# A mixture-of-experts encoder on one core: the down weights of 24 experts a layer move to GpSimd's DMA queue

### What does this kernel compute?

```python
for l in range(DEPTH):                                   # DEPTH = 2
    h = rms_norm(x, norm_mix[l])
    ...                                                  # attention part
    x = x + merged @ w_out[l]
    x = x + hier_moe(rms_norm(x, norm_ffn[l]), ...)
return rms_norm(x, norm_final)

def expert_block(xb, e):                                 # inside hier_moe
    hid = silu(xb @ w_gate[e]) * (xb @ w_up[e])          # w_gate, w_up: 1024 x 512
    return hid @ w_down[e]                               # w_down: 512 x 1024
```

### What was edited?

The down words of 24 experts a layer (4 to 16 and 20 to 30) are asked for by GpSimd on its own DMA queue, with semaphores of their own; the gate and up words of all experts, and the down words of the others, stay with SyncE. The conditions under which a transfer may start (`down_done` of the expert that had the place) are unchanged, and TensorE waits for the same data. `weights_of` and `late_home` only move, so that both engines' programs can call them.

```diff
+DOWN_ON_POOL = [e for e in range(PLACES + 1, E - 1) if not LISTED <= e < LISTED + PLACES]
...
-TURNS_SLOT = [TURNS_MIX + TURNS_PLACE[s // 3] for s in range(RING)]
+
+
+def downs(e, place, on_pool):
+
+    return sum(place_of(d) == place and (d in DOWN_ON_POOL) == on_pool for d in range(e))
+
+
+TURNS_SLOT = [TURNS_MIX + (downs(E, s // 3, False) if s % 3 == 2 else TURNS_PLACE[s // 3]) for s in range(RING)]
...
+        pool_down_in = [sem(f"pool_down_in{i}") for i in range(PLACES)]
...
                     expert(l, e, 0)
                     expert(l, e, 1)
+                    if e in DOWN_ON_POOL:
+                        return
                     sp.wait_ge(down_done, l * E + before + 1)
-                    if before == TWICE:
-                        sp.wait_ge(twice_pe, l * 3 + 3)
                     expert(l, e, 2)
...
+                for e in DOWN_ON_POOL:
+                    pool.wait_ge(down_done, l * E + e - PLACES + 1)
+                    if e - PLACES == TWICE:
+                        pool.wait_ge(twice_pe, l * 3 + 3)
+                    if place_of(e) == LATE:
+                        pool.dma_start(late_home(2), weights_of(l * E + e, 2)).then_inc(pool_down_in[LATE], 16)
+                    else:
+                        pool.dma_start(kw(3 * place_of(e) + 2), weights_of(l * E + e, 2)).then_inc(pool_down_in[place_of(e)], 16)
...
+                    if e in DOWN_ON_POOL:
+                        down_in = (pool_down_in[place_of(e)], 16 * (l * downs(E, place_of(e), True) + downs(e, place_of(e), True) + 1))
+                    elif place_of(e) == LATE:
+                        down_in = (late_in[2], 16 * (l * downs(E, LATE, False) + downs(e, LATE, False) + 1))
+                    else:
+                        s = 3 * place_of(e) + 2
+                        down_in = (slot_in[s], 16 * (l * TURNS_SLOT[s] + TURNS_MIX + downs(e, place_of(e), False) + 1))
...
-                        pe.wait_ge(arrives[2], loaded)
-                    expert_down(dn, e % 2, (arrives[2], loaded) if e == E - 1 else None).then_inc(down_done, 1)
+                        pe.wait_ge(*down_in)
+                    expert_down(dn, e % 2, down_in if e == E - 1 else None).then_inc(down_done, 1)
```

More of the change, by code:

```diff
@@ L514, in gate_tile, with weights_of, late_home @@
             return u, kn(u % RING)[:, :, g % 4 * P:(g % 4 + 1) * P], ring_r[u % RING][:, :, g % 4 * P:(g % 4 + 1) * P]
+        def weights_of(index, i):
+            name = ("w_exp_gate", "w_exp_up", "w_exp_down")[i]
+            return A[name].rearrange("l e a b -> (l e) a b")[ds(index, 1), :, :].rearrange("o (p k) n -> p (o k) n", p=P)
+        def late_home(i):
+            return late_down if i == 2 else late_gu[:, i, :, :]
         BIAS_SRC, CONSTS = 3, 3
@@ L530, in _ @@
             proj_last = [T_QK, T_QK + 4, T_QK + 8, QKV_TILES] + [QKV_TILES + 4 * (i + 1) for i in range(4)]
[L532 to L538, removed]
             def half_weights(index, i, half):
```

### What did one profiled run look like?

How to read it: one execution, slowest core, us unless ns; L and a number is a source line. 1 busy time by engine, 2 the same in 40 slices (tenths; PEclk the granted TensorE clock), 3 DMA queues, 4 the chain that set the end, 5 groups by cost and what they waited for, 6 DMA issues and landing times.

```text
span 1279.0 us, 22353 instructions
## 1 busy us (share of the span) xinstructions
PE 963.8 (75%) x9928; PEld 673.1 (53%) x9928; DVE 448.1 (35%) x914; ACT 320.5 (25%) x702; POOL 13.4 (1%) x27
## 2 busy tenths in 40 slices
PE   7999999966566556666799999998655656665575
PEld 6998985433324324333389989764433323332332
DVE  5588763221122121111165888623212111111111
ACT  5468642110000100010164785321010001010001
POOL 1100000000000000000010000000000000000000
PEclk9999999987888788888899999999878888788888
DMA  9954379999999999999997343899999999999995
GB/s 330 369 212 141 141 311 395 428 425 429 426 428 426 425 428 426 429 425 429 400 371 260 124 185 146 332 416 426 427 427 427 428 426 427 427 427 427 427 426 234
DMA packets 56915, 467.18 MB, mean 365 GB/s; under 512 B 4089, under 2 KB 6197, under 8 KB 31472
## 3 DMA queue, kind: packets, MB, share of 16 engines
q1 hardware_dynamic: 55232, 460.16, 87.1%
q0 software_dynamic: 1584, 5.55, 1.4%
HBM read 464.62 MB, written 1.07 MB: 364 GB/s over the span
## 4 chain that ended last, share of the span: by engine, by line
DMA 53%; PE 41%; ACT 2%; DVE 2%; SPq 1%; issue 1%; DVEq 0%
DMA late<-in_w_exp_up_dram 29%; DMA ring<-in_w_exp_up_dram 23%; PE psT L857 11%; PE psT L869 2%; PE psA L767 2%; PE psT L767 2%; PE psT L768 2%; PE psT L769 2%; PE psA L768 2%; PE psA L769 2%; PE psA L950 1%; PE psA L951 1%; PE psA L952 1%; PE psS L1030 1%; PE psS L806 1%; PE psO L726 1%
## 5 line engine op out<-in xcount | busy, mean ns | idle before, releaser
L1931 DVE TENSOR_TENSOR late<-moe,psT 128x128 f32<-128x128 f32 x64 | 24.0, 375 | 513.9 <-ACT moe L1470 513.8
L857 PE MATMUL psT<-ring,hT 128*32 128x256 f32 x1280 | 103.4, 494 | 93.7 <-DMA ring<-in_w_exp_up_dram 82.5
L857 PE MATMUL psT<-ring,late 128*32 128x256 f32 x1536 | 109.5, 448 | 68.5 <-DMA ring<-in_w_exp_up_dram 67.3
L1470 ACT ACTIVATE moe<-psT 128x128 f32<-128x128 f32 x64 | 17.8, 278 | 524.9 <-PE psT L857 524.9
L857 PEld LDWEIGHTS psT<-ring,hT 128*32 128x32 f32 x1280 | 54.3, 141 | 141.4 <-issue 129.4
L857 PEld LDWEIGHTS psT<-ring,late 128*32 128x32 f32 x1536 | 64.4, 128 | 111.3 <-issue 92.8
L869 PE MATMUL psT<-ring,late 128*32 128x256 f32 x1408 | 85.1, 382 | 36.9 <-DVE late L1933 30.7
L1483 ACT ACTIVATE hT<-psT 32x256 f32<-32x256 f32 x124 | 46.3, 374 | 215.9 <-PE psT L869 215.2
L1948 DVE COPY hT<-psT 32x256 f32<-32x256 f32 x124 | 52.6, 424 | 113.3 <-PE psT L869 112.5
L857 PE MATMUL psT<-late 128*32 128x256 f32 x640 | 56.5, 529 | 44.9 <-DMA late<-in_w_exp_up_dram 44.9
L869 PEld LDWEIGHTS psT<-ring,late 128*32 128x32 f32 x1408 | 42.4, 109 | 81.3 <-DVE late L1933 51.7
(11 more groups left out here) (359 smaller groups left out, 1685.8 us busy)
## 6 DMA issues: line engine op xcount, KB each, us to landing
ring<-in_w_exp_down_dram SPq DMA_DIRECT2D x44, 2048.0 KB, 39.3
ring<-in_w_exp_gate_dram SPq DMA_DIRECT2D x42, 2048.0 KB, 33.6
ring<-in_w_exp_up_dram SPq DMA_DIRECT2D x42, 2048.0 KB, 38.1
late<-in_w_exp_up_dram SPq DMA_DIRECT2D x20, 2048.0 KB, 37.3
late<-in_w_exp_gate_dram SPq DMA_DIRECT2D x20, 2048.0 KB, 32.8
late<-in_w_exp_down_dram SPq DMA_DIRECT2D x18, 2048.0 KB, 39.5
ring<-in_w_in_dram SPq DMA_DIRECT2D x16, 2048.0 KB, 23.5
ring<-in_w_out_dram SPq DMA_DIRECT2D x4, 2048.0 KB, 8.1
```

Source lines behind the costliest of these rows:

```text
L857: m = pe.matmul(psT[SLOTS * g:SLOTS * (g + 1), b, 0:2 * P], x_cols(k), gu[:, :, k, g * P:(g + 1) * P], start=(k == 0), stop=(k == KD - 1))
L1470: act.activation(sg[:, :], psT[:, e % 2, 0:P], ACT.Silu).then_inc(sg_ready, 1)
L1931: dve.tensor_tensor(hid_rows, by_row(sg[:, :]), by_row(psT[:, e % 2, P:2 * P]), ALU.mult).then_inc(hid_ready, 1)
```

### How fast was the old version?

| | us |
|---|---|
| median of 3 runs | 1278.66 |
| lowest and highest | 1276.8, 1282.25 |
| the profiled execution's own time | 1280.8 |
| its span in the trace | 1279.0 |
| TensorE busy | 963.8 (75%) |
| VectorE, ScalarE, GpSimd busy | 448.1, 320.5, 13.4 |

### Faster or slower?

The edit hardly moved the run time (+0.39%).

| | before | after |
|---|---|---|
| median, us | 1277.3 (20 runs) | 1283.1 (20 runs) |
| lowest and highest | 1276.52, 1282.25 | 1281.96, 1286.14 |
| ratio after / before | | 1.0039, 95% interval 1.0033 to 1.0046 |
| profiled execution's own time | 1280.8 | 1284.04 |
| its span in the trace | 1279.0 | 1282.2 |

A forecast was written before the change was run, and what follows sets the result against it. The prediction took the DMA to bound the kernel where the change acts; with bytes, backlog and last transfers unchanged, its terms summed to zero, 1 or 2 us either way, giving 1279 us, range 1269 to 1298.

The forecast's parts named there:

- The DMA bounds the kernel where the change acts: In three 100 us stretches of experts only, DMA share is 1.01 at 427 GB/s; TensorE is busy 59 to 64 us.
- no byte is added or removed: Expert loads: only the order moves; an expert's three transfers stay 6.29 MB, 14.7 us at 427 GB/s.
- Downs land early and hold the gates and ups back: Moved downs, formerly behind some 35 us of queued loads, share the engines with gates and ups and land early.
- the backlog stays and the DMA doesn't run dry: Among the experts, one or two experts' gates and ups, 9.8 us each, stay pending against 5 us of products.
- The last bytes and the work behind them stay too: At the last expert, whose down stays on SyncE's queue, the last bytes and following work stay unchanged.
- a sum of zero, give or take 1 or 2 us: Whole kernel: the change nets zero, with 1 or 2 us either way; within 0.5%: 0.56.
- The start of a layer's experts at 410 GB/s: First 60 us of a layer's experts run at 410, not 427 GB/s; another order could fill or widen 2.4 us.
- The strongest way to slower: Moved downs: GpSimd's software queue moves bytes more dearly, likelier about 1290 us; slower by over 0.5%: 0.28.
- 1367 us at its rate so far: Moved downs at the software queue's earlier 310 GB/s: 236 us would become 325 us, and the time 1367 us.

### Why was the prediction right on the DMA and missed the end of each layer?

**Main cause.** The change lets each down overtake the gates and ups that were asked for earlier. The last gates and ups of a layer then arrive closer together than TensorE can use them, and the last expert starts late. In the profiles the ups of experts 29, 30 and 31 landed at 402.4, 417.0 and 431.7 us after the layer's first expert products before the change, and at 412.1, 421.9 and 431.8 us after it. From the landing of the ups of 29 to the start of the products of 31 TensorE needed 24.3 us in the first layer (22.4 in the second) for two experts, the combine and the start of the new `x`; the landings gave it 29.3 us before and 19.7 after. So the last expert started 4.6 us after its words in the first layer and 2.8 in the second, where it had been 0.1. Up to 2.6 us of that came back, since its 64 gate and up products took 3.7 us, where they had taken 6.3 at a clock that fell to 1.2 GHz. With only the three downs of experts 28, 29 and 30 moved, six transfers in all, the kernel took 1.0029 (1.0018 to 1.0040) times as long as before, against 1.0039 (1.0033 to 1.0046) for all 48. With those three put back and the other 21 a layer left moved, it was 1.0018 (1.0006 to 1.0029). So the tail is the main part of the loss, 2.7 to 3.7 of about 5.0 us by these runs. A cross-check by rows: with 3.6 us of TensorE's combine at the tail of the second layer left out, the last expert of the changed kernel, which had followed without a wait, started 2.6 us sooner and waited 2.11 us for its words, while in the kernel before only its wait grew, from 3.01 to 7.86 us. The times were 1.0022 (1.0011 to 1.0033) and 1.0003 (0.9991 to 1.0015); the last down products of that layer started 1.0 and 0.1 us sooner.

**The DMA bounds the kernel where the change acts, and no byte is added or removed.** Right. The 427 GB/s of three stretches of 100 us stayed 427, and the last down of each layer landed at the same time to 0.1 us (436.7 and 436.7 us in the first layer).

**Downs land early and hold the gates and ups back; the backlog stays and the DMA doesn't run dry.** Right. A moved down took 15.3 us from issue to landing instead of 39.3, and in 6 us with both queues at work one had 98 packets and the other 90. The Trainium skill says in "DMA: Bandwidth & Descriptors", section "Issuing engines are not separate DMA queues", that transfers of all issuing engines run on the same 16 DMA engines and interleave, and that asking from several of them saves only the time of asking. The traces agree about the rate, 427 GB/s either way.

**"The last bytes and the work behind them stay too", and so a sum of zero, give or take 1 or 2 us.** This is the step that failed. The kernel lost about 5.0 us; putting the three tail downs back took 2.7 of them away, and moving these three alone cost 3.7 (2.3 to 5.1). The time still fell in the range of 1269 to 1298 us and within 0.5%, but the 5.0 us lie outside the 1 or 2 of the sum: that the lateness at the end costs no more was not reckoned, and is luck. The last bytes did stay. But what follows them is all that TensorE hasn't finished by then, and this had grown. The prediction asked of each point of the layer whether the DMA would still have something to do, and not whether TensorE would keep up with gates and ups that come at 9.8 us an expert, a figure that it gave itself. In the middle of a layer it needn't keep up, since a late TensorE also asks late for the next words, and the DMA sets the mean pace; at the end no further transfers hide its lateness. TensorE's side stood in the timeline of the kernel before: 3.7 to 5.4 us of gate and up products, 1.1 of hidden values and 1.9 of down products, then 4 us for the new `x` behind expert 29, or 1.2 and 3.6 us for the combine behind expert 30, which makes 12 us an expert.

**The start of a layer's experts at 410 GB/s, which another order could fill or widen by 2.4 us a layer.** Neither happened: it was 411 GB/s after the change in the first layer's 60 us, and 408 against 409 from 830 to 880 us in the second.

**The strongest way to slower: the software queue moves a byte more dearly, about 1290 us, or 1367 us at its rate so far.** This did not happen. In the changed kernel it moved 106.21 MB at 416 GB/s of engine time, the hardware queue 359.50 MB at 409. With the 26 downs of experts 4 to 16 moved alone the ratio was 0.9995 (0.9985 to 1.0005). The 310 GB/s before the change went with packets of 3.5 KB, which the prediction suspected as its reason; a moved down added 144 packets of 14.6 KB each. No run varied the packets alone. The 325 us behind the 1367 set this rate against 427 GB/s; against the hardware queue's 413 by the same count it would have been 314 us.

**What stays open.** With the three tail downs put back, the runs still show 2.3 us (0.8 to 3.7). The profile doesn't: the last down products of each layer start at 438.0 and 438.3 us after the first expert products, as in a second profile of the kernel before (437.9 and 438.2), and the last expert waits for its words again. Between profiles whose tails are the same, two things differ: TensorE's granted clock at the last expert (3.7 to 6.6 us for the same 64 products), and 1.6 us at the start of the program. Whether the 21 downs change how often the clock is low at the last expert was not shown.

The start is a rival for the rest, and it was not settled. The first expert products came at 196.7 to 196.8 us in both profiles of the kernel before, with the downs of 4 to 16 moved alone, and in the changed kernel without the last combine. They came at 198.2 to 198.4 us in the changed kernel, with the three tail downs put back, with these three moved alone, and in the kernel before without the last combine. Runs side by side suggest that the start goes with the program and not with the execution: 13 of 35 runs of the kernel before were under 1277.0 us, but none of 12 with the three put back (lowest 1278.25) and none of 12 of the kernel before without the combine (lowest 1277.41), two kernels with the late start and the tail as it was. With the downs of 4 to 16 moved, which has the early start, it was 3 of 12, in another set of runs. If that is so, some 1.5 us of the 5.0, of the 3.7 for the three downs alone and of the 2.3 are the start and not the tail. The 2.3 would then be 0.7, with 1.5 either way, and the tail would be worth about 3.5 us. Taken the same way, the omitted combine gained 0.7 us in the changed kernel and 1.1 in the kernel before, neither clear of zero, so that these two times decide nothing and only the waits in the rows do. The 2.7 us between the changed kernel and the one with the three put back stand, as both start late.

The profiles of the changed and the unchanged tail lie closer together than the runs: the last down products start at 439.9 us on average in the five layers that have the changed tail with its combine and at 438.5 us in the nine that have the unchanged one with it, which is 1.4 us a layer and 2.8 in all, against 5.0 measured. With the start's 1.5 it is 4.3.

### What carries over to other kernels?

When this stream of loads was split over two queues, the rate stayed (427 GB/s) and the order changed: the queue with less behind it overtook. In the middle of a stage that loads bound, this cost nothing that the runs show (0.9995, 0.9985 to 1.0005, with 13 downs a layer moved). For the last few units of such a stage write down when their words land in the new order, and hold the gaps against what the compute engine needs for each, its combines and drains included. Let the last units come in the order in which they are used.

### What did the runs show of the hardware that was not expected?

- The same 64 gate and up products of the last expert took 3.7 us in the five layers where TensorE came to them straight from other work. After waits of 2.11 to 7.86 us for their words they took 4.9 to 6.6 us, with the granted clock at 1.2 GHz from some point in the wait or up to 0.7 us behind it; in one layer, after a wait of 1.48 us, 3.66 us. The length of the wait alone does not decide it. In the second profile of the kernel before, expert 30 waited 2.38 us and its products took 3.66:

```profile
1244.09 3.66 PE L857 MATMUL psT<-ring,late 128*32 128x256 f32 x64 [2.38 <-DMA ring<-in_w_exp_up_dram]
```

  So the lateness of the changed kernel was partly repaid by the faster clock. Where the tail is as before, its combine included, the last down products start between 436.6 and 439.6 us, with 3.66 and 6.59 us for the 64 products; how much of the spread from 1275.1 to 1282.5 us in the runs of the kernel before this makes was not shown.
- The start of the program is two-valued: the first expert products came at 196.7 to 196.8 us in four profiles and at 198.2 to 198.4 in four. The granted clock from 15 to 20 us (the third number from the end) is 1.00 in the profile of the kernel before,

```profile
15.00:20.00 5.00, 5.00 (x43) 4.96 (x42) 2.69 (x3) 2.70 (x6) 2.11 (x4) 1.00 1.05 387
```

and 0.72 in that of the changed kernel:

```profile
15.00:20.00 5.00, 5.00 (x34) 5.00 (x33) 2.71 (x3) 2.42 (x5) 2.08 (x4) 0.72 1.05 387
```

The moved downs alone don't decide it: it was 0.70 in the kernel before less its last combine, and 1.00 in the changed kernel less that combine. What does was not shown.
